# State-space value tiles: 128 wide with zeros, or 64 wide in the two halves of the array

**Profile.** The page is one execution under the profiler, slowest core; times in us unless marked ns, Lnnn a source line. Parts: engine busy times, 40 slices in busy tenths (PEclk is TensorE's granted clock), DMA queues, the critical chain, the costliest instruction groups (busy, mean ns, idle before and its releaser), DMA issues.

```text
span 2682.3 us, 28113 instructions
## 1 busy us (share of the span) xinstructions
PE 2409.6 (90%) x10084; PEld 1811.1 (68%) x10084; DVE 1203.5 (45%) x1132; ACT 715.9 (27%) x1074; POOL 930.9 (35%) x741
## 2 busy tenths in 40 slices
PE   5998878889899999999998689888989998999998
PEld 4787445557678888888886366656656665688877
DVE  6354563355863333333335864544344334511132
ACT  3212455552221111111112233333333223300022
POOL 2353011118754444444443132212223322344441
PEclk8999989999999999999999789999999999999999
DMA  3111000002111111111111110000001001011121
GB/s 113 44 47 39 0 16 16 23 16 87 63 57 46 46 47 47 47 47 47 47 47 41 71 40 24 23 23 24 24 24 39 31 31 32 32 47 47 54 103 63
DMA packets 30306, 115.13 MB, mean 43 GB/s; under 512 B 3368, under 2 KB 3752, under 8 KB 29616
## 3 DMA queue, kind: packets, MB, share of 16 engines
q1 hardware_dynamic: 28080, 101.16, 11.4%
q10 hardware_dynamic: 2176, 13.27, 1.2%
HBM read 106.03 MB, written 8.39 MB: 43 GB/s over the span
## 4 chain that ended last, share of the span: by engine, by line
PE 73%; DVE 17%; ACT 5%; issue 5%; POOL 0%; DVEq 0%; DMA 0%; ACTq 0%; SPq 0%; POOLq 0%
PE PG L460 14%; PE PG L466 14%; PE PG L465 14%; PE PG L826 4%; PE PG L832 4%; PE PG L831 4%; PE PG L872 2%; PE PG L690 2%; PE PT L702 1%; DVE RS L1653 1%; PE PO L713 1%; PE PO L651 1%; PE PO L895 1%; PE PT L967 1%; PE PO L967 1%
## 5 line engine op out<-in xcount | busy, mean ns | idle before, releaser
L433 POOL TENSOR_TENSOR WH<-WR,zero 128x512 fp32r<-128x512 f32 x368 | 407.9, 1108 | 1681.6 <-PE PG L460 919.6
L436 POOL TENSOR_TENSOR WL<-WR,WH 128x512 fp32r<-128x512 f32 x368 | 525.1, 1427 | 28.8
L460 PE MATMUL PG<-HH,WH 128*128 128x512 f32 x1264 | 494.2, 391 | 13.4 <-ACT RAW L1159 7.3
L465 PE MATMUL PG<-HL,WH 128*128 128x512 f32 x1264 | 493.0, 390 | 0.0
L466 PE MATMUL PG<-HH,WL 128*128 128x512 f32 x1264 | 493.0, 390 | 0.0
L460 PEld LDWEIGHTS PG<-HH,WH 128*128 128x128 f32 x1264 | 238.1, 188 | 67.2 <-POOL WL L436 9.1
L465 PEld LDWEIGHTS PG<-HL,WH 128*128 128x128 f32 x1264 | 238.0, 188 | 49.7 <-issue 0.2
L466 PEld LDWEIGHTS PG<-HH,WL 128*128 128x128 f32 x1264 | 238.0, 188 | 49.6
L826 PE MATMUL PG<-HH,WH 128*128 128x512 f32 x544 | 229.9, 423 | 4.5 <-ACTq L1453 2.6
L832 PE MATMUL PG<-HH,WL 128*128 128x512 f32 x544 | 214.2, 394 | 0.0
L831 PE MATMUL PG<-HL,WH 128*128 128x512 f32 x544 | 213.6, 393 | 0.0
(11 more groups left out here) (376 smaller groups left out, 3627.5 us busy)
## 6 DMA issues: line engine op xcount, KB each, us to landing
WR<-weights SPq DMA_DIRECT2D x184, 512.0 KB, 3.3
RAW<-x SPq DMA_DIRECT2D x8, 512.0 KB, 8.2
x_spill<-X ACTq DMA_DIRECT2D x4, 1024.0 KB, 3.9
X<-x_spill ACTq DMA_DIRECT2D x1, 4096.0 KB, 14.3
y<-RAW ACTq DMA_DIRECT2D x8, 512.0 KB, 2.8
POSI<-positions ACTq DMA_DIRECT2D x1, 512.0 KB, 3.4
sqf<-squares SPq DMA_DIRECT2D x1, 256.0 KB, 2.6
vec<-vectors SPq DMA_DIRECT2D x1, 157.5 KB, 2.3
```

The costliest lines, as they stand in the source:

```text
L433: pool.tensor_tensor(WH[:, s, part], WR[:, s, part], zero[:, :].to_broadcast([P, HALF]), ALU.add).then_inc(w_hi, 1)
L436: pool.tensor_tensor(WL[:, s, part], WR[:, s, part], WH[:, s, part].bitcast(F32), ALU.subtract).then_inc(w_split, 1)
L460: m = pe.matmul(out[:, cut], WH[:, slot, w], hi[:, cut], start=n == 0, stop=False)
L465: pe.matmul(out[:, cut], WH[:, slot, w], lo[:, cut], start=False, stop=False)
```

**Starting point.**

- time, median of 3 (lowest to highest): 2682.66 us (2681.93 to 2682.83)
- the profiled execution's own time; its span: 2684.11 us; 2682.3 us
- PE, PEld, DVE, ACT, POOL busy: 90%, 68%, 45%, 27%, 35%
- PE share of the chain that ended last: 73%; line 651 (values) 1%
- 280 to 290 us (state-space loop, first group): PE busy 10.00 us, granted clock 1.00
- 290 to 302 us (its second part): PE busy 11.49 us, granted clock 1.00
- 302 to 309 us (between the groups): PE busy 3.78 us, granted clock 0.67
- 386 to 396 us (attention, for comparison): PE busy 6.80 us, granted clock 1.00

**Task.**

```
scores = einsum("bclhn,bcshn->bhcls", ch, bh) * decay_in     # decay exp(a_l - a_s), l >= s
y_diag = einsum("bhcls,bcshp->bclhp", scores, xdt)           # xdt = x * dt, 64 per head
...
y = ssd_scan(xs * dt[..., None], dt * a, bm, cm) + xs * d_skip[:, None]
return rms_norm(y * silu(z), norm_w)
```

**Patch.** XD loses its zeros and has 64 columns per head. The values of a block wait for both heads' PP; then, for each half of the targets, head 0 writes rows 0 to 63 of PO and head 1 rows 64 to 127, in turn. Each head's pv_used is counted at its product in the second half of the targets. The memset that wrote the zeros is gone. The attention stage's values (line 713) have this form in both kernels.

```diff
-        XD = at("XD", 72, [P, TT, 2, P])
+        XD = at("XD", 72, [P, TT, 2, P // 2])
...
                 def values(j):
-                    for hh in range(2):
-                        pe.wait_ge(pp_ready, 16 * grp + 2 * j + hh + 1)
-                        for h in range(j // 4, 2):
-                            a = max(h * HALF, j * P)
-                            m = pe.matmul(PO[:, h, a - h * HALF:HALF], XD[:, j, hh, :],
-                                          PP[:, hh, a:(h + 1) * HALF],
-                                          start=j == 0 and hh == 0,
-                                          stop=hh == 1 and j == 4 * h + 3)
-                        m.then_inc(pv_used, 1)
+                    pe.wait_ge(pp_ready, 16 * grp + 2 * j + 2)
+                    for h in range(j // 4, 2):
+                        a = max(h * HALF, j * P)
+                        for hh in range(2):
+                            m = pe.matmul(PO[hh * 64:(hh + 1) * 64, h, a - h * HALF:HALF], XD[:, j, hh, :],
+                                          PP[:, hh, a:(h + 1) * HALF], start=j == 0, stop=j == 4 * h + 3)
+                            if h == 1:
+                                m.then_inc(pv_used, 1)
...
-            step(dve.memset(XD[:, :, :, :].rearrange("p a b c -> p (a b c)"), 0.0))
...
-                    ins = dve.tensor_tensor(XD[:, :, hh, hh * 64:(hh + 1) * 64],
+                    ins = dve.tensor_tensor(XD[:, :, hh, :],
```

**After the run.** Change in run time: +0.22%.

The changed kernel took 2686.89 us against 2681.92 us for the kernel before, a ratio of 1.0022 with a 95% interval of 1.0013 to 1.0031: slower by about 5 us, where 0.9 us was forecast. The same changed kernel, timed twice more, took 2684.86 us (ratio 1.0012, 1.0003 to 1.0021) and 2686.89 us (1.0019, 1.0010 to 1.0028). The times are medians; a ratio is taken over all runs of both kernels, and can differ from the quotient of the two medians by up to 0.0004.

The account below looks back on a forecast made before the run. TensorE alone set the loops' pace before; then, alternating with VectorE, 11.9 us multiplies, 7.7 values and 3.0 tails and handoffs make 22.6 against 22.3. The other group loses about 0.5: together some 0.9 more, 2683.6 us, range 2680.8 to 2687.5.

Parts of the forecast that it names:

- The halved products: State-space loops: alternating 64-wide products of two heads share the array, so values streaming falls from about 15.4 to 7.7 us per group.
- The alternation: State-space loops: one PP buffer per head makes values and multiplies take turns; a loop takes 22.6 us against 22.3 before.
- the multiplies: VectorE's sixteen masking products in a state-space loop, falling evenly from 1.20 to 0.29 us each, 11.9 us together.
- the values with their tails: TensorE's values in a loop: 7.7 us of streaming, plus a fixed tail estimated at 0.3 us for each of eight blocks.
- The 74 us: The share of the 2682 us that the forecast gave to the state-space loops, where the change acts.
- The memset: Ahead of the state-space loops: removing its 1.76 us gains nothing, as VectorE still sat idle 0.47 us for the transposes.
- The clock: Rival, both state-space loops: TensorE with gaps loses full clock, adding up to 15 us, 2698 us; slower overall given 0.11.
- a stretch of attention with gaps: Evidence against a loss of clock: an attention stretch with TensorE busy 6.80 of 10 us kept clock 1.00.

**Why the prediction was wrong: the loops were right, the clock was not.**

**The main cause.** The values of a block wait for both heads' multiplies, so TensorE stands still for about 3 us ahead of the first block of each loop, and has shorter new gaps ahead of the others. Its granted clock then fell from 2.4 to 1.2 GHz at the first gap in one of three traces, and in all three it was low for longer at the norm behind the loops, whose products took 6.65 instead of 5.38 us. Spare products in all its gaps in the loops, which left the loops as long as they were (22.33 and 22.56 us), brought the kernel from 2686.89 us, a ratio of 1.0022, back to 2681.94 us, a ratio of 1.0003 (0.9994 to 1.0012). That TensorE's gaps cost the time is shown by this. That it is mainly the first gap rests on traces: with spare products ahead of the first block alone the state-space stage took 94.03 us and its loops kept full clock; with spare products ahead of all other blocks alone it took 96.26 us, with the clock fallen at the open gap in both loops; the kernel before took 93.75. The times agree in order but do not settle it: 2684.43 us (1.0006) and 2686.82 us (1.0018), where the changed kernel with no gap filled took 2684.86 us (1.0012) on the same chip, each within about 0.0009.

**The halved products: right.** The forecast was that two heads' 64-wide products share the array, as in the attention stage. The first block's values fell from 3.70 to 1.99 us. The Trainium skill says in "TensorE: Matmul & The Clock Gate", Part 3, section "The mechanism", that products at different tile positions of the array overlap. This case's trace agrees for two column halves in f32, with those numbers.

**The alternation: right.** The forecast was that values and multiplies would alternate, because PP has one buffer per head, and a loop would take some 22.6 and 22.8 us instead of 22.3. Measured at full clock: 22.43 and 22.57. The terms came out too: in the first loop the multiplies took 11.5 us against 11.9 forecast, and the values with their tails 9.9 against 10.1 (7.7 of streaming and eight tails of 0.3). (The 74 us that the forecast gave the loops are the whole stage with its preparation; the two loops together took 44.6 us before.) With a second PP buffer the loops took 17.41 and 19.09 us and the kernel 2676.18 us, ratio 0.9979; with the narrow tiles in the old order, each head waiting for its own multiply, 19.80 and 20.02 us and a ratio of 0.9984. So the gain of the halved products, 2.3 to 2.5 us a loop even with one buffer, was spent on the new order with its single buffer: the wait for both heads, and both heads' buffers released together. No run separates these two.

**The memset: right.** Nothing was expected of its removal; with one of the old size put back the kernel took 2685.62 us, ratio 1.0014, still slower. VectorE merely waited longer for the transposes, 2.92 us.

**The clock: wrong.** The step that failed: the sum held the clock at its old course. A fall was named as the way to be slower, with up to 15 us and little chance, because a stretch of attention with gaps, 386 to 396 us, had kept 1.00. That stretch was taken for the loop, though its gaps are not the loop's first one, which the forecast had not looked at: TensorE was idle for 1.78 us there before and is for 2.95 to 3.04 us now. And the trace of the kernel before already held a warning a little later in the same attention stage, where TensorE stood still for 2.66 us and the granted clock was then 0.50 from 403.3 to 406.6 us. These are TensorE's row and the window there (busy us and instructions of PE, PEld, DVE, ACT, POOL; then the granted clock):

```profile
402.85 4.71 PE L702 MATMUL PT<-sqf,PR 128*128 128x128 f32 x23 [2.66 <-ACT PTB L1257]
404.00:412.00 8.00, 7.27 (x35) 4.05 (x36) 0.00 (x0) 3.00 (x6) 0.00 (x0) 0.83 0.00 0
```

Measured, the clock is not lost for a whole loop but for a short piece of it:

- In one trace the clock was at 0.50 from 279.8 to 283.2 us, and the first loop took 23.79 us instead of 22.31. Two others of the changed kernel kept full clock in both loops, at 22.4 and 22.6 us.
- In all three the norm behind the loops came later, 11.6 us from the end of the second loop to the reciprocal instead of 10.33. These windows are of the kernel before and then of the changed one:

```profile
341.90:345.30 3.40, 3.40 (x5) 1.34 (x5) 1.83 (x2) 3.30 (x4) 0.00 (x0) 0.50 0.00 0
345.30:351.00 5.70, 5.45 (x20) 3.52 (x20) 4.42 (x3) 5.39 (x6) 2.34 (x2) 1.00 0.00 0
```

```profile
341.20:347.90 6.70, 5.92 (x7) 2.52 (x8) 3.50 (x3) 5.82 (x6) 0.00 (x0) 0.50 0.00 0
347.90:351.00 3.10, 3.10 (x14) 2.26 (x13) 1.19 (x1) 2.32 (x3) 1.99 (x2) 0.99 0.00 0
```

The norm's eight products began at 341.69 us before and at 341.98 after; what counts is not these times but where the clock fell. Before, it fell some 0.2 us after they had begun, TensorE was at work in the whole low stretch, and the clock was back after 3.4 us; after, they began some 0.8 us after the fall (5.92 of 6.70 us busy), and the clock stayed low twice as long. With spare products in all the loops' gaps the norm's products took 5.30 us, and with the first gap alone filled 5.34. The Trainium skill says in "TensorE: Matmul & The Clock Gate", section "What's actually happening", that the clock is set by how busy TensorE has been recently; the spare products agree with that.

**The account.** Between like traces the state-space stage grew by 2.2 us (91.52 to 93.7) and 2.3 us (93.75 to 96.05), and the rest of the program by 1.1 to 1.2: about 3.4 us, where the three timings say 2.6 to 5.1 us. Where the clock stayed at 1.00 in the loops, the stage's 2.2 us are 0.4 in the two loops, 0.5 between them and 1.3 behind them; where it fell in the first loop, the 2.3 us are 1.7 in the loops, 0.7 less between them and 1.3 behind them. What makes the 1.1 us behind the stage, where the code is the same, stays open. It does not follow the loops' gaps: that part took 2324.6 us before and 2325.8 in the changed kernel, 2325.7 in the trace with all gaps filled, 2324.4 with the first alone filled and 2325.3 with the others alone filled. So about a third of the loss seen in the traces is not explained.

**What to carry to other kernels.**

When two small products share the array, do not make both wait for the later operand: issue each head as its own operand is ready (2677.81 us here, against 2686.89), and look for a second buffer before counting on the halved time (2676.18 us). When TensorE leaves the critical path of a loop, its gaps have a price of their own: look at the longest new gap, not at the mean load, and price it by what the same products take at the lower clock. For differences of a few us in a long program, one trace of each side is not enough; here two traces of one and the same kernel differed by 2.2 us in one stage of 92.

**What the hardware showed unexpectedly.**

Products of two heads in the two column halves overlapped without being issued in turn. With all products of one head ahead of the other's, the second block's eight instructions took 1.73 us, against 1.72 when issued in turn and 3.17 with the wide tiles. This needs both operands in time: the first block, whose second head had to wait for its multiply, took 3.10 us, against 1.94 in turn.

A gap of about 3 us in TensorE's work lowered the clock in some executions and not in others. After 2.95 us it was at 0.50 in one trace; after 3.04 us it stayed at 1.00 in another. At the norm, the same eight products took 1.27 us more where they began 0.8 us after the clock's fall than where it fell 0.2 us after they had begun.
